# New step orders for the engine streams of a decoder layer

**Profiler page.** How to read it: one execution, slowest core, us unless ns; L and a number is a source line. 1 busy time by engine, 2 the same in 40 slices (tenths; PEclk the granted TensorE clock), 3 DMA queues, 4 the chain that set the end, 5 groups by cost and what they waited for, 6 DMA issues and landing times.

```text
span 1769.8 us, 25178 instructions; the slowest of 8 cores (1758.0 to 1769.8 us)
## 1 busy us (share of the span) xinstructions
PE 1658.1 (94%) x8360; PEld 763.0 (43%) x8524; DVE 769.3 (43%) x1250; ACT 619.7 (35%) x1043; POOL 201.4 (11%) x347
## 2 busy tenths in 40 slices
PE   6999999999978888799999997999999999999996
PEld 2444444444434444344444443444444444444444
DVE  4424213222656677546447465354541331232246
ACT  4310110111526666457566766222431001101132
POOL 3100100200313333200000000000010000001021
PEclk9999999999989999899999998999999999999999
DMA  8420420660230000121222110464015123204113
GB/s 230 71 45 11 66 45 16 99 104 1 96 125 7 13 1 13 21 44 37 37 40 40 33 28 11 75 169 119 1 17 85 25 36 54 36 1 84 24 48 143
DMA packets 29595, 95.13 MB, mean 54 GB/s; under 512 B 3232, under 2 KB 5408, under 8 KB 26912
## 3 DMA queue, kind: packets, MB, share of 16 engines
q0 software_dynamic: 23472, 65.19, 21.5%
q1 hardware_dynamic: 6000, 28.34, 4.2%
HBM read 133.52 MB, written 16.78 MB: 85 GB/s over the span
## 4 chain that ended last, share of the span: by engine, by line
PE 81%; DVE 5%; issue 5%; ACT 4%; DMA 3%; POOL 2%; DVEq 0%; ACTq 0%; POOLq 0%; another core or an unknown queue 0%
PE bank L350 16%; PE bank L338 16%; PE bank L377 15%; PE bank L508 13%; PE bank L609 3%; PE bank L588 3%; PE bank L634 3%; PE bank L399 2%; DMA s_wgu<-wgu 2%; PE bank L572 2%; PE bank L620 2%; PE bank L553 1%; PE bank L596 1%; DVE s_xnT L968 1%; PE bank L428 1%
## 5 line engine op out<-in xcount | busy, mean ns | idle before, releaser
L338 PE MATMUL bank<-s_xnT,s_wgu 128*128 128x512 bf16 x1381 | 333.4, 381 | 10.8 <-DMA s_wgu<-wgu 5.9
L711 ACT ACTIVATE s_sg<-bank 128x512 f32<-128x512 f32 x176 | 104.9, 597 | 669.4 <-PE bank L338 656.3
L350 PE MATMUL bank<-s_xnT,s_wgu 128*128 128x512 bf16 x1379 | 333.1, 381 | 3.8 <-DVE s_actT L990 2.3
L990 DVE TENSOR_TENSOR s_actT<-s_sg,bank 128x512 bf16<-128x512 f32 x176 | 120.8, 688 | 465.5 <-PE bank L350 451.7
L377 PE MATMUL bank<-s_actT,s_wd 128*128 128x512 bf16 (+1 forms) x1443 | 308.5, 369 | 4.8 <-DVE s_hT L1012 3.2
L508 PE MATMUL bank<-s_xnT,s_watt 128*128 128x512 bf16 x1118 | 271.5, 384 | 7.5 <-ACT s_vT L814 2.1
L338 PEld LDWEIGHTS bank<-s_xnT,s_wgu 128*128 128x128 bf16 x1408 | 137.5, 98 | 179.9 <-issue 16.6
L377 PEld LDWEIGHTS bank<-s_actT,s_wd 128*128 128x128 bf16 x1472 | 143.4, 98 | 162.9 <-issue 4.9
L350 PEld LDWEIGHTS bank<-s_xnT,s_wgu 128*128 128x128 bf16 x1408 | 138.5, 98 | 170.5 <-issue 6.8
L1012 DVE SCALAR_TENSOR_TENSOR s_hT<-bank,s_hT 128x512 f32<-128x512 f32 (+1 forms) x200 | 132.0, 668 | 149.4 <-PE bank L377 147.7
L508 PEld LDWEIGHTS bank<-s_xnT,s_watt 128*128 128x128 bf16 x1152 | 106.5, 99 | 129.9 <-issue 21.3
(11 more groups left out here) (141 smaller groups left out, 1421.4 us busy)
## 6 DMA issues: line engine op xcount, KB each, us to landing
s_wgu<-wgu POOLq DMA_DIRECT2D x44, 512.0 KB, 6.3
s_wd<-wd POOLq DMA_DIRECT2D x44, 256.0 KB, 12.2
s_watt<-watt POOLq DMA_DIRECT2D x36, 256.0 KB, 3.8
hsp<-s_hT SPq DMA_DIRECT2D x4, 2048.0 KB, 6.7
s_hT<-hsp SPq DMA_DIRECT2D x4, 2048.0 KB, 10.3
s_hT<-xT POOLq DMA_DIRECT2D x6, 1024.0 KB, 26.1
outT<-s_hT SPq DMA_DIRECT2D x6, 1024.0 KB, 5.1
s_whg<-whg POOLq DMA_DIRECT2D x8, 512.0 KB, 17.0
```

The source lines that it names most:

```text
L338: i = h.matmul(banks[gb][:], lhsT=w[:, kc * 128:(kc + 1) * 128], rhs=xnT[:, kc, tsl(tt)], start=kc == 0, stop=kc == 7)
L350: i = h.matmul(banks[ub][:], lhsT=w[:, (8 + kc) * 128:(9 + kc) * 128], rhs=xnT[:, kc, tsl(tt)], start=kc == 0, stop=kc == 7)
L711: h.activation(out=sg[f][n % 2][:], in_=banks[n % 2][:], func=AF.Silu).then_inc(s["silu%d" % f], 1)
L990: h.tensor_tensor(out=actT[f][:, j - FFN_GROUPS[gi][0], tsl(tt)], in0=sg[f][n % 2][:], in1=banks[2 + n % 2][:], op=ALU.mult).then_inc(s["h ...
```

**Timings so far.**

| what | before |
|---|---|
| median of 3 runs (lowest to highest) | 1772.45 us (1767.47 to 1814.61) |
| time of the profiled execution | 1771.48 us |
| its span, slowest core (all cores) | 1769.8 us (1758.0 to 1769.8) |
| PE busy with matmuls, share of the span | 1658.1 us, 94% |
| DVE, ACT, POOL busy | 769.3, 619.7, 201.4 us |
| share of PE in the chain that ended last | 81% |
| granted clock of PE, mean of the slowest core | 0.984 |

**Task.**

```python
def reference(x, ffn1_norm, ffn1_w_gate_up, ffn1_w_down, mix_norm, w_in, ...):
    h = x
    h = h + 0.5 * _swiglu(_rmsnorm(h, ffn1_norm[l]), ffn1_w_gate_up[l], ffn1_w_down[l])
    h = h + _mixer(_rmsnorm(h, mix_norm[l]), w_in[l], ...)
    h = h + 0.5 * _swiglu(_rmsnorm(h, ffn2_norm[l]), ffn2_w_gate_up[l], ffn2_w_down[l])
    return _rmsnorm(h, final_norm)

def _swiglu(x, w_gate_up, w_down):
    a, b = jnp.split(x @ w_gate_up, 2, axis=-1)
    return (jax.nn.silu(a) * b) @ w_down

def _mixer(u, w_in, lower_bound, hg_out_norm, w_branch_hg, w_branch_att, w_out):
    ...
    y_hg = _hgrn2(hg_q, hg_f, hg_i, hg_og, lower_bound, hg_out_norm)   # gated linear recurrence, chunks of 64
    # three groups of dilated sliding-window attention, weighted by their softmax denominators
    y_att = jnp.einsum('gbshe,gbsh->bshe', jnp.stack(outs), wts).reshape(B, S, ATT_WIDTH)
    merged = (jax.nn.sigmoid(gate_hg) * (y_hg @ w_branch_hg)
              + jax.nn.sigmoid(gate_att) * (y_att @ w_branch_att))
    return merged @ w_out
```

**Patch.** Beginnings and ends of the tables, as the diff has them:

```diff
 ORDER_PE = """
-a8 f5 a4 f4 a4 f4 a4 f7 a4 f4 a4 f a4 f247 b f2 b f2 b f2 b f3 b f2 p2 b f b p2 f b f p2 f p2 f2 p2 b f b p2 f b f3 b
-f3 b f3 b3 s2 v2 q v2 q v4 q2 s v2 q2 s4 v s p2 v p s2 p s q2 v2 q s4 q p s p v2 p s2 p s q2 v2 q s4 v s p2 v p s2 p
...
-u2 q4 A q2 A q A q A u A2 u A u3 A u A3 u3 A u A2 u3 A u A2 u2 A43 B96 w4 c w2 c w2 c w2 c w2 c w2 c w2 c w2 c w4 c w
...
-d g2 d g3 d g3 d g d2 g5 d g d2 g4 d g3 d2 g4 d g d g2 d3 g2 d4 g d
+a9 f9 a7 f4 a f7 a3 f2 a4 f2 a4 f2 a4 f251 b f3 b f b2 f4 b f4 b3 p2 f p2 f3 b3 f b f5 p2 f p2 b4 p3 v2 s2 v6 p v2 s
+q2 v2 s4 q s q p2 q s2 v2 s p2 q v2 s4 q2 s p2 q s2 p v s v p v2 q s4 v s v p2 v s2 p2 s v q2 v2 q s4 q s p2 v2 s2 p
...
+A2 u A u2 A u A2 u2 A u2 A3 u A u2 A2 u A10 u A3 u A33 B90 w4 B6 c w2 c w2 c w2 c w2 c w2 c w4 c w c w7 c w9 c w2 c
+w3 c3 w4 c2 w6 c2 w3 c2 w5 c2 g c2 g2 w2 c2 g3 c2 g w4 g c2 g3 c2 g236 d g d g4 d2 g7 d4 g5 d2 g3 d2 g9 d3 g2 d g2 d8
 """
 ORDER_ACT = """
...
-u4 A u2 A u4 A u4 A t16 A14 B32 c14 g c8 g c2 g c10 g c4 g c2 g83 d50
...
+A u2 A u4 A u4 A u2 A2 u2 A u A u A t2 A7 t14 A5 B31 c B c31 g2 c2 g2 c4 g2 c2 g82 d50
 """
 ORDER_DVE = """
...
-g11 k8 g7 k8 g5 k8
...
+k3 g2 k g k3 g2 k2 g2 k4 g3 k3 g4 k2 g4 k4 g3 k2 g5 k16
 """
```

More of the change, by code:

```diff
@@ L30 @@
 ORDER_PE = """
-a8 f5 a4 f4 a4 f4 a4 f7 a4 f4 a4 f a4 f247 b f2 b f2 b f2 b f3 b f2 p2 b f b p2 f b f p2 f p2 f2 p2 b f b p2 f b f3 b
-f3 b f3 b3 s2 v2 q v2 q v4 q2 s v2 q2 s4 v s p2 v p s2 p s q2 v2 q s4 q p s p v2 p s2 p s q2 v2 q s4 v s p2 v p s2 p
-v s v q v2 s4 q s p2 v2 s2 p2 s q v2 q s4 q p s p v2 p s2 p s q2 v2 q s4 q p s p q2 p s2 p v s v q v2 s4 v s p2 v p
-s2 p v s v q v2 q s4 p s p v2 p s2 p s q u q v2 q u2 s5 p2 u2 p s2 p u s q2 v2 q2 s4 u2 s p2 u q p s2 p v s v q u v2
-u q v2 s4 u v s p2 v p s2 p v s v q s4 v s p2 v p s2 p s q2 v2 q s4 q s p3 s2 p v s v q2 s4 q s q2 s2 q s q3 s4 q s q
@@ L36 @@
[L36 to L40, removed]
@@ L41 @@
-u2 q4 A q2 A q A q A u A2 u A u3 A u A3 u3 A u A2 u3 A u A2 u2 A43 B96 w4 c w2 c w2 c w2 c w2 c w2 c w2 c w2 c w4 c w
-c w g2 c2 w5 c w c w2 c w2 c w4 c w c w g3 c2 w4 c w2 c w2 c w2 c w4 c w c w g3 c2 w4 c w2 c w2 c g c g235 d g2 d g2
-d g2 d g3 d g3 d g d2 g5 d g d2 g4 d g3 d2 g4 d g d g2 d3 g2 d4 g d
+a9 f9 a7 f4 a f7 a3 f2 a4 f2 a4 f2 a4 f251 b f3 b f b2 f4 b f4 b3 p2 f p2 f3 b3 f b f5 p2 f p2 b4 p3 v2 s2 v6 p v2 s
+q2 v2 s4 q s q p2 q s2 v2 s p2 q v2 s4 q2 s p2 q s2 p v s v p v2 q s4 v s v p2 v s2 p2 s v q2 v2 q s4 q s p2 v2 s2 p
@@ new lines @@
+s p q3 s4 v s v p2 q s2 p s v2 p q2 s4 q s q p2 s2 q v s v q v2 q p v s4 v s p v2 q p s2 q p s v q v p2 u s4 q s q v2
+p s2 u2 p s q2 p2 v q s4 q s u2 p2 u q p2 s2 u2 q s v u q3 s4 q s p2 v u q s2 q u v s p2 u q2 v2 q2 v2 q2 s5 p2 v q
+s2 p s q p v q v2 q v2 q s5 p v2 s3 q p q v2 p2 s4 q s u q2 s2 q2 v2 u q s u2 q3 s4 p s u2 q2 p u2 q s2 q p s p q4 s4
+u2 s q2 u2 q s2 q s q2 u2 q3 u s q u q s3 q s u q3 u q3 u2 q2 u2 q8 u3 q2 u q8 u3 q2 u q6 u q2 u2 q6 u2 q u q2 u2 q u
+q2 u3 q3 u q u A q2 A q A q2 u q3 u q3 u3 q5 u q2 u3 q u q4 u3 q u q4 u2 A2 q2 A2 q A q3 u q2 u q2 u3 q u q3 u2 q u q
@@ new lines @@
+u q2 u3 q u q3 u2 q6 A2 q2 A q3 u q5 u3 q2 u q5 u q2 u q u q u q u q6 A u2 q2 A q A q3 u q2 u q3 u3 q u q4 u2 q u q u
+q3 u q u3 q4 u q2 u A q2 A q A q3 u q4 u q2 u2 q u2 q3 u2 q u2 q3 u2 q u q u q4 u q2 u A q2 A q A q3 u q2 u3 q2 u q12
+A q5 A3 q u q2 A2 q u q A u A u A u q2 u3 q3 u q2 u3 q u q4 u q2 u3 q4 u q2 u q2 u2 q2 A u A u q2 A q A2 q A u A2 u
+A2 u A u2 A u A2 u2 A u2 A3 u A u2 A2 u A10 u A3 u A33 B90 w4 B6 c w2 c w2 c w2 c w2 c w2 c w4 c w c w7 c w9 c w2 c
+w3 c3 w4 c2 w6 c2 w3 c2 w5 c2 g c2 g2 w2 c2 g3 c2 g w4 g c2 g3 c2 g236 d g d g4 d2 g7 d4 g5 d2 g3 d2 g9 d3 g2 d g2 d8
@@ L44 @@
 """
 ORDER_ACT = """
[L46 to L50, removed]
@@ L51 @@
-q2 u2 q u2 q u2 q4 A q4 A u2 q u2 q u2 q u2 q u2 q u2 q u2 q u2 q8 A q2 u2 q u2 q t q t2 q t2 q t2 q t q t2 q t2 q t
-q t2 q t q3 u2 q2 u2 q2 u2 q u2 q u2 q2 u2 q u2 q u2 q u2 q2 u2 q4 A u2 q u2 q u2 q u2 q u2 q u2 q u2 q u2 q7 A q2 t
-u2 q t u2 q t3 q t2 q t q t2 q t2 q t q t2 q t q2 u2 q u2 q4 u2 q u2 q u2 q2 u2 q u2 q u2 q u2 q2 u2 q A q4 A q2 u2 A
-u4 A u2 A u4 A u4 A t16 A14 B32 c14 g c8 g c2 g c10 g c4 g c2 g83 d50
+a2 0 a6 f a4 f2 a4 f a4 f a2 f a2 f22 0 f60 b20 p4 b12 p2 b5 p4 b p2 b2 p4 v2 p2 v4 q v s v s2 v q p4 v3 p2 q v2 s v
@@ new lines @@
+s2 q p4 v p2 v s3 v q p6 q v2 s v s2 q p4 v3 p2 q s3 v3 p q p3 v3 q s p s2 p q p4 v q v p2 s v s2 q3 p4 v q v2 s p s2
+p u v2 u v q p4 u q p2 s3 u q p3 u2 p q p2 v3 q s u s2 u q2 p v3 p3 q v p2 q v s3 q p6 q v q v2 s v s2 q v3 q p q p
+v3 s q s2 p q p q u2 v2 u v u2 q u p2 q s3 u2 q p4 u q p2 q u q s3 u q u2 q u q2 u2 q3 s q s2 u q u2 q2 u2 q t2 u q
+t2 q2 u2 q u2 t2 q2 t2 q2 u2 q4 t2 q u2 t u q2 t u q t2 q t q u t q u3 q2 u2 q u2 q6 A q u2 q u q u q2 u2 q u4 q2 u q
+u3 q u2 q2 A q3 A q2 u2 q u2 q u3 q2 u3 q u2 q u2 q u2 q t q t2 q t2 q t2 q4 t3 q t u2 q2 u2 t2 q t2 q t q A q u2 q u
@@ L55 @@
+q3 u q6 u q u2 q u A u q u q u q u2 q u q u2 q u3 q2 u q4 A q2 u q u q u q u3 q u q u3 q u q u2 q u q u q u q4 A q2
+u2 q u2 q t q t2 q t q t q t4 q2 t2 q t q t3 A q t q2 A q u2 q u A u q u q u3 q u2 q3 u2 q u2 q2 u3 q2 u2 q u q A q3
+A u2 A u4 A u4 A u2 A2 u2 A u A u A t2 A7 t14 A5 B31 c B c31 g2 c2 g2 c4 g2 c2 g82 d50
 """
 ORDER_DVE = """
-0 a 0 a x5 a x3 a x8 f a f2 a2 f x3 a x5 f2 x8 f146 p2 f11 y8 f5 p f p2 y8 p f p2 f4 p f4 y8 f6 y8 s2 o v o s9 v p2
-s4 p s2 v s7 p2 v s4 p s2 v s7 p2 s4 p s9 v p2 s4 p s2 v s7 p2 v s4 p s2 v s7 p2 s2 v s2 p s9 p2 s4 p s2 v s7 p2 v s4
@@ L59 @@
-p s2 v s2 u s2 u s3 u2 p2 u s2 u s2 p s2 v s2 u s2 u s3 u p2 u2 s2 u v s2 p s2 u s2 u s2 u s3 p2 u s2 v s2 p s9 v p2
-s4 p s2 v s5 p2 s2 v s2 p s7 p2 s2 v s20 u4 s2 u20 A4 u24 t3 A t3 u2 t u3 t u13 A u22 A u24 A u4 t7 u t u13 A u24 A
-u22 A u4 t7 u t u35 A2 u4 A u6 A u6 A u6 A u2 A t8 A14 B64 w10 z8 w2 g w6 z8 w2 g w6 z8 w2 g2 w4 g z8 g158 k8 g6 k8
-g11 k8 g7 k8 g5 k8
+02 a2 x8 a2 f x8 f2 a3 x f x3 a x4 f2 x2 f x6 f145 p2 f14 y2 f2 y6 f5 y8 f4 p f y5 f2 p f3 p y3 f p3 y8 p s2 v o s4 v
+s5 p2 s2 v s2 p s4 v s5 p2 s2 v s2 p s9 p2 s4 p s2 v s7 p2 v s4 p s9 v p2 s4 v s9 p3 s2 v s8 p s3 o p s2 p s2 v s9 p
@@ new lines @@
+v u p2 s2 u s2 u v s6 p s3 u2 p2 u s2 u3 s2 p u s8 v s u p2 u2 s2 u s2 u s2 v s2 u p s5 p2 s4 p s5 v s4 p2 v s5 v s8
+v s p u2 s u2 s u s u s5 p2 u4 s2 u s2 p s3 p s2 u s2 u p u3 s2 u s2 u2 s3 u s u2 s3 u3 s u3 v s u3 t u t u5 t u t u5
+t u3 t u t u3 t u18 A u20 A u24 t3 A t2 u4 t2 u t u9 A u26 A u24 A u4 t4 A t3 u A t u27 A u6 A u2 A u2 A u2 A u6 A u6
+A u4 A2 u2 A3 u t u A7 t7 A5 B60 w B2 w B w3 B w6 z2 w z w3 z w z w4 z2 w z w6 z8 w z8 g2 w2 g w2 g3 z4 g z3 g z g158
+k3 g2 k g k3 g2 k2 g2 k4 g3 k3 g4 k2 g4 k4 g3 k2 g5 k16
@@ L63 @@
 """
 ORDER_POOL = """
-l14 a8 F f F7 f F6 h8 F f F4 b8 p b p b6 o3 b s8 p s o s7 p s8 p s8 p s o s7 p s8 p o s8 p s8 p s8 p s8 p s2 o s6 p
-s8 p s7 p s5 o s2 p s7 o s7 A2 o3 A o12 A o12 A3 B2 A B2 w2 B4 G4 g G7 g G7 g G4 d16
+l14 a8 F3 f F5 f F6 h8 F5 f b13 p b3 p o3 s8 p s8 p o s8 p s8 p s8 p o s8 p s8 o p s8 p s8 p s8 o p s4 o s4 p s8 p o
+s14 o p s7 p o s7 o A2 o15 A o8 A o A3 B2 A B w2 B5 G6 g G5 g G7 g G4 d16
 """
```

**After the run.** Run time went down by 2.8%.

The kernel after took 1720.45 us (median of 4 runs, 1719.53 to 1720.88), against 1771.65 us before in the same comparison. The ratio is 0.9718, with a 95% interval of 0.9699 to 0.9737: about 50 us faster. The forecast was 1764 us, in a range of 1747 to 1781 us.

A forecast was written before the change was run, and what follows sets the result against it. TensorE's serial work was taken as the bound, matmuls filling 1658.08 of 1770 us. Savings of 0 at the merge, 3 at the handover, 2 for states, 3 for weave and 1 at the end summed to 9 us; forecast 1764 us, range 1747 to 1781.

The forecast's parts named there:

- This stays: Whole kernel: TensorE's matmuls fill 1658.08 of 1770 us and keep that time, since no step is added or removed.
- 112 us of idle time: Whole kernel: the only time outside TensorE's matmuls that can move; about 27 us of it lie in the two stretches shown.
- one restart after a wait: Mixer, after the merge's longest wait: eight matmuls took 3.57 us, and this slow restart stays.
- about as many covering steps as before: Recurrence: its waits for states, 9.0 us in eight pieces, meet similar cover from other steps; 2 us taken off.
- the handover: First feed-forward block to mixer: three half-projections behind the last norm sum cover about 3 us of the 7.4 us wait.
- the finer weave: Rest of the mixer: estimated to save 3 us of the 27 us.
- The end: End of the kernel: 1 us saved, where VectorE keeps the last sixteen norm steps behind all residuals.
- The merge's wait for a tanh behind the division steps: Mixer: the longest wait, 10.5 us, mostly stays; net 0, give or take 2 us.
- The danger named for the other side: Strict tables: an early step that isn't ready stops everything behind it; eight new waits of about 2.5 us give 1790 us.

**Why the prediction was wrong.**

The direction was right, the size was not: 9 us were forecast, and the measured change is 50 us, 1771.65 to 1720.45 us.

**The main cause.** The new order of the mixer, the middle of the kernel, leaves TensorE less idle and less often at half speed. With it alone and everything else old the kernel took 1737.06 us, 35 us less than the kernel before. On a core with complete records the mixer took 667 instead of 702 us; TensorE's idle time in it fell from 60 to 41 us, and the time of matmuls at half speed from 28.3 to 8.3 us.

By the traces this happens in two places. The recurrence goes through sixteen units, one for each of four heads in each quarter of the sequence. The first six end 12 us earlier. Beside the last ten stand 166 more matmuls, nearly all of the attention; these units take 14 us longer (150 instead of 136 us), and the rest of the attention and the first merge, which come behind the recurrence, shrink from 392 to 355 us. That most of this work finds room in TensorE's gaps is shown by a run: with the new order everywhere, but those attention steps put back behind the recurrence, the kernel took 1756.64 us, 36 us more than with the new order, though the recurrence ended only 5 us earlier. By the traces 23 of these 36 us are what the place of the work gained over the old order; the other 13 are probably lost because the moved steps were not woven anew, which no run shows by itself. The 12 us of the first six units are read from traces alone: with the new order only up to the sixth unit the kernel was 11 us ahead there, lost 8 of them at the seam between the two orders, and in the end took 1767.33 us, 3 us less than before.

**"This stays", said of TensorE's 1658 us of matmul time, was the step that failed first.** The prediction held the busy time fixed, since no step is added or removed, and let only 112 us of idle time move, of which it took 9. But busy time includes matmuls at half the clock. (The 112 us were read on a core whose profile lacks 164 matmul records; on a core with complete records the idle time before is 97 us.) On that core the idle time of the whole run fell by 28 us (97.3 to 68.9) and the matmul time by another 20 us (1665 to 1645), with the same matmuls. In the mixer alone 19 us are idle time, 10 us come from matmuls that no longer run at half speed (28.3 to 8.3 us of them), and about 4 us is the listed end of the last matmul before each of 23 gaps that are gone. The low clock was there to be read, 0.92 in two stretches of the mixer, but it was spoken of for one restart after a wait only and never entered the sum.

The Trainium skill, in "TensorE: Matmul & The Clock Gate", section "HAM oscillation — how this bites in real kernels", works out such a loss as the time at the low clock times one half. By that rule, as an estimate, the mixer's 44.4 us at half speed before would cost 22 us; here matmuls ran in only 28.3 of them, so the trace shows 14 us, and the rest of the low time is the wait itself.

**The covering steps were miscounted.** The recurrence's waits for its states, 9.0 us, were to meet "about as many covering steps as before", worth 2 us. Counted over all sixteen units, the steps of other streams between the states' products and their use are 76 in TensorE's old table and 101 in the new one, and the wait went to 0.7 us. With the attention steps put back, which takes most of them from the last three units, it was 11.2 us between 600 and 760 us alone. The prediction gave 3 us to the handover, 2 to the states and 3 to the finer weave; these 8 us together measured 35 us.

**The end was mis-sized.** 1 us was set down; with the new order in the last part alone, behind the second feed-forward block's last gate/up product, the kernel took 1758.56 us, 13 us less. The prediction saw VectorE's sixteen norm steps at the very end and took them for harmless. What pays lies before them: VectorE no longer takes eight norm steps, 5.4 us, in one run while residuals that free TensorE's banks stand behind them, and TensorE asks for its norm sums later. Neither does it alone: VectorE's new table by itself changed nothing (ratio 0.9994), TensorE's by itself cost 11 us (1782.38 us, with 15.7 us of waits for residuals). No other table differs in this part.

**What held.** The merge's wait for a tanh behind the division steps stays, as forecast: 10.1 instead of 10.5 us, and the eight matmuls behind it still take 3.57 us. The wait for the normed tile at the handover fell by 4 us, where 3 us were forecast; but with the other changes there the first six units ended 12 us earlier. The danger named for the other side, a step that stands before its inputs are there, showed only in a mixture of the two orders: with the new order up to the sixth recurrence unit and the old one behind it, TensorE stood for 5.3 us at the seam, and the kernel ended 3 us ahead.

**What to carry to other kernels.**

Where a chain over several engines leaves gaps on the matmul engine, count how much work of other streams is done beside it, and not only how long the engine waits: here 166 more matmuls made the chain's last ten units 14 us longer and what stood behind it 37 us shorter. Before calling busy time fixed, split it by the granted clock, and price a small wait together with the half-speed matmuls that follow it. Orders of engines that hand tiles to each other are to be changed and judged together: one alone can give nothing, or cost what the pair saves.

**What the runs showed of the hardware.**

Short waits close together were followed by the low clock, without any long one: before, between 700 and 760 us, TensorE waited about 12 us in all, never more than 2.1 us at a time, and the clock records of that core show 13.7 us at half speed there, with matmuls in 11 us of them. In the kernel after, TensorE waited about 5 us in all in the same stretch, at most 0.8 us at a time, and the clock stayed at full speed. These are two stretches of two kernels; how short or how rare the waits have to be is not shown.

Low clock costs nothing where nothing runs: at the end of the kernel after, 6.9 us at half speed fall into the last wait for the norm and the store, and no matmul lies in them.
